# A hybrid mixer and product-key expert layer on eight cores: other places for token loads, key products, query weights and the first expert rows

**Trace summary.** The page is one execution under the profiler, slowest core; times in us unless marked ns, Lnnn a source line. Parts: engine busy times, 40 slices in busy tenths (PEclk is TensorE's granted clock), DMA queues, the critical chain, the costliest instruction groups (busy, mean ns, idle before and its releaser), DMA issues.

```text
span 636.4 us, 5571 instructions; the slowest of 8 cores (617.0 to 636.4 us)
## 1 busy us (share of the span) xinstructions
PE 446.7 (70%) x1726; PEld 209.6 (33%) x1726; DVE 325.1 (51%) x791; ACT 218.1 (34%) x556; POOL 168.6 (26%) x168
## 2 busy tenths in 40 slices
PE   3998918989959975677766765656665676566664
PEld 2886806764645532333311220111121121010000
DVE  4766925323446024585439437537646636634442
ACT  4522213322214123757322523422422423422222
POOL 3020102101142050342333343332332333332210
PEclk9998967888867876698977886676686585655555
DMA  8968082820078589799999999999999999999993
GB/s 234 335 235 312 0 258 73 266 67 31 1 225 269 183 263 334 224 324 338 333 341 334 332 335 340 344 340 330 335 338 340 338 342 338 332 336 341 342 343 131
DMA packets 27181, 172.75 MB, mean 271 GB/s; under 512 B 3984, under 2 KB 4112, under 8 KB 9104
## 3 DMA queue, kind: packets, MB, share of 16 engines
q0 software_dynamic: 18432, 134.23, 63.1%
q1 hardware_dynamic: 8720, 38.17, 17.9%
HBM read 171.86 MB, written 0.52 MB: 271 GB/s over the span
## 4 chain that ended last, share of the span: by engine, by line
DMA 39%; PE 33%; DVE 13%; issue 7%; ACT 6%; POOL 2%; SPq 0%; DVEq 0%; POOLq 0%; ACTq 0%
DMA rows<-in_table,expert 35%; PE out_ps L747 13%; PE out_ps L868 6%; DVE rows L1332 6%; DMA wq_pair<-in_wq 3%; PE wide_ps L747 2%; PE turn_ps L835 2%; PE turn_ps L718 2%; PE wide_ps L805 2%; PE turn_ps L782 1%; DMA w_kv<-in_w_kv 1%; ACT act_out L1045 1%; PE wide_ps L726 1%; PE wide_ps L765 1%; ACT diag L1048 1%
## 5 line engine op out<-in xcount | busy, mean ns | idle before, releaser
L868 PE MATMUL out_ps<-rows,diag 128*64 128x512 f32 x512 | 201.7, 882 | 128.3 <-ACT diag L1048 127.7
L1332 DVE CUSTOM_DVE_ANT_0 rows<-rows,h 128x1024 f32<-128x1024 f32 x128 | 156.1, 1224 | 165.2 <-DMA rows<-in_table,expert 163.8
L664 POOL DMA_INDIRECT rows<-in_table,expert x128 | 138.8, 1084 | 294.6 <-PE out_ps L868 223.4
L868 PEld LDWEIGHTS out_ps<-rows,diag 128*64 128x64 f32 x512 | 33.4, 175 | 261.3 <-ACT diag L1048 251.7
L1043 ACT ACTIVATE act_out<-act_in 128x1 f32<-128x1 f32 x128 | 25.9, 202 | 246.7 <-DVE act_in L1332 246.6
L1048 ACT ACTIVATE diag<-ident_dup,act_out 128x64 f32<-128x64 f32 x128 | 44.5, 348 | 4.2
L669 POOL TENSOR_TENSOR group_r<-group_r,minus_half 128x8 f32<-128x8 f32 x11 | 20.2, 1835 | 82.4 <-DVE group_r L1178 82.3
L1045 ACT ACTIVATE act_out<-act_out,gate 128x1 f32<-128x1 f32 x128 | 37.7, 294 | 4.2
L747 PE MATMUL out_ps<-w_hi,x_hi 128*128 128x512 f32 x56 | 25.0, 447 | 12.0 <-DVE w_kv_lo L1243 11.0
L835 PE MATMUL turn_ps<-wq_pair,h2T 128*64 128x256 f32 x160 | 22.6, 431 | 8.1 <-DMA wq_pair<-in_wq 8.1
L735 PE MATMUL turn_ps<-ident,qk_norm 128*128 128x128 f32 x44 | 8.7, 334 | 25.3 <-issue 25.3
(11 more groups left out here) (179 smaller groups left out, 572.0 us busy)
## 6 DMA issues: line engine op xcount, KB each, us to landing
wq_pair<-in_wq SPq DMA_DIRECT2D x3, 2048.0 KB, 16.4
w_conv<-in_w_conv SPq DMA_DIRECT2D x5, 1024.0 KB, 14.4
w_kv<-in_w_kv SPq DMA_DIRECT2D x8, 512.0 KB, 11.6
x_tok<-in_x_tok SPq DMA_DIRECT2D x8, 512.0 KB, 14.4
w_out<-in_w_out SPq DMA_DIRECT2D x1, 4096.0 KB, 14.9
wq_late<-in_wq SPq DMA_DIRECT2D x2, 2048.0 KB, 14.5
x_t<-in_x_t SPq DMA_DIRECT2D x5, 512.0 KB, 8.5
w_q<-in_w_q SPq DMA_DIRECT2D x1, 2048.0 KB, 18.3
```

The lines of the kernel that those rows point to most:

```text
L664: pool.indirect_dma_start(rows[b][:], None, table, bass.IndirectOffsetOnAxis(ap=expert[:, g:g + 1], axis=0)).then_inc(gathered[b], 16)
L868: last = pe.matmul(sum_place(g // SLOTS, half), diag[g % DIAGS][:], rows[ROW_PLACE[g]][:, D + half * HALF:D + (half + 1) * HALF], start=Fa ...
L1332: dve.tensor_tensor_reduce(out=row[:, 0:D], in0=row[:, 0:D], in1=h2[g // SLOTS][:], scale=1.0, scalar=0.0, op0=ALU.mult, op1=ALU.add, accu ...
```

**Timings so far.**

| what | before |
|---|---|
| time, median of 3 runs | 629.55 us (629.36 to 636.57) |
| the profiled execution's own time | 638.56 us |
| its span, slowest of 8 cores (core 7) | 636.4 us (617.0 to 636.4) |
| busy: TensorE, VectorE, ScalarE, GpSimd | 446.7, 325.1, 218.1, 168.6 us |
| gathered expert rows (queue q0) | 134.23 MB, 63.1% of 16 engines' span |
| other loads (queue q1) | 38.17 MB, 17.9% |
| chain that ended last | DMA 39%, PE 33%, DVE 13%, issue 7%, ACT 6%, POOL 2% |

**Task.**

```python
def hybrid_mixer(h, ...):                       # h = rmsnorm(x)
    q, k, v, cf_a, cf_gate, sc_b, sc_c, sc_x = jnp.split(h @ w_in, [...], axis=-1)
    q, k = rmsnorm(q per 64 columns), rmsnorm(k per 64 columns)
    a = rmsnorm(diff_attention(q, k, v, lam), subln_g) * (1.0 - lam_init)
    u = silu(group_layernorm(causal_depthwise_conv(cf_a * sigmoid(cf_gate), cf_dw) + cf_dw_b))
    c = sc_b * causal_depthwise_conv(sc_c * sc_x, sc_w)
    return jnp.concatenate([a, u, c], axis=-1) @ w_out

def peer(xc, wq, keys, u_tab, v_tab):           # xc = rmsnorm(x + mixer)
    q = (xc @ wq).reshape(-1, 8, 2, 128)
    sub = jnp.einsum("thcd,hcnd->thcn", q, keys)
    s_top, i_top = lax.top_k(sub, 16)
    ...                                         # 16 best of the 256 sums per head
    g = softmax(sel_s)
    act = gelu(einsum("thkd,td->thk", u_tab[eid], xc))
    return einsum("thkd,thkd->td", (g * act), v_tab[eid])    # 128 experts for each token
```

**Change tried.** Seven things move. The loads of token tiles 4 and 5 (`tokens`) wait for the projection `q` alone and stand ahead of the expert keys and of the row-wise tiles 6 and 7. `split_x` of tiles 4 and 5 stands behind `key_norm` of 2 and 3, and `constants` later. The filler places of tile 4 and of tile 5's keys in the attention are others. The keys of tiles 6 and 7 are done in turns, k by k, and the first two row buffers wait for the first half of them (`keys_halved`). Norms and turns of the keys 6 and 7 go to slots 0 to 2, the values of tile 5 to slot 0 in a wide PSUM place, those of 6 and 7 to slots 1 to 4. `QUERY_ROWS` is gone, so that four rows are gathered at first instead of six. The query weights of pair 1 go over those of pair 0 and wait for `query` 0, 0; those of pair 2 go to the second half of `wq_pair` and wait for the values of tiles 5 and 6.

```diff
-KEY_ROWS, VALUE_ROWS, QUERY_ROWS = (0, 1, 2, 3), (4, 5, 6, 7), (8, 9)
+KEY_ROWS, VALUE_ROWS = (0, 1, 2, 3), (4, 5, 6, 7)
-AT_ONCE = len(KEY_ROWS + QUERY_ROWS)
+AT_ONCE = len(KEY_ROWS)
...
-    steps += ... + [("split_x", AHEAD[2])] * (s == 0) + [("w_out", s, i) for i in range(4)]
-    steps += ... + [("split_x", AHEAD[3])] * (s == 0) + [("w_out", s, i) for i in range(4, KT)]
+    steps += ... + [("w_out", s, i) for i in range(4)]
+    steps += ... + [("split_x", AHEAD[2]), ("split_x", AHEAD[3])] * (s == 0) + [("w_out", s, i) for i in range(4, KT)]
-ROOM = {"scores": 2, "turn_probs": 1, "combine": 3, "turn_a": 1, "add_x": 2, "turn_h2": 1}
+ROOM = {"scores": 1, "turn_probs": 1, "combine": 2, "turn_a": 1, "add_x": 3, "turn_h2": 2, "copy_query": 2}
...
-    steps += [..., ("key_sums", 1), ("constants",)]
+    steps += [..., ("key_sums", 1)]
-    steps += [("q",), ..., ("split_x", 3), ("conv_in", 4)]
-    steps += keys_of(2) + [("turn_q",), ("short",), ("ln_mean",), ("token_rms", 1), ("split_x", 4), ("key_sums", 2), ("key_norm", 2)]
+    steps += [("q",), ..., ("split_x", 3), ("conv_in", 4), ("constants",)]
+    steps += keys_of(2) + [("short",), ("token_rms", 1), ("turn_q",), ("ln_mean",), ("key_sums", 2), ("key_norm", 2), ("split_x", 4)]
-    steps += keys_of(3) + [("token_rms", 2), ("split_x", 5), ("key_sums", 3), ("key_norm", 3)]
+    steps += keys_of(3) + [("token_rms", 2), ("key_sums", 3), ("key_norm", 3), ("split_x", 5)]
...
-    last = keys_of(AHEAD[2]) + keys_of(AHEAD[3])
     for step in attention_steps(0) + query_steps(0, 0):
-        if step == ("choose", 0, 0, 0):
-            steps += [x[1] for x in later]
-            steps += last
+        if step == ("copy_match", 0, 0):
+            steps += [x[1] for x in later] + [("key", n, k) for k in range(KT) for n in LATE[1:]]
             later.clear()
         put(step)
-        if step == ("choose", 0, 0, 3):
-            put(("key_sums", AHEAD[2]))
-        if step == ("choose", 0, 0, 4):
-            put(("key_norm", AHEAD[2]))
-    return steps + [("key_sums", AHEAD[3]), ("turn_k", AHEAD[2]), ("key_norm", AHEAD[3])]
+    return steps + [("key_sums", LATE[1])]
...
-    spread([x for n in LATE for x in values_of(n) + [("value_out", n)]], 0, 7)
-    at[1].insert(0, ("turn_k", TT - 1))
-    spread(query_steps(0, 1), 7, 12)
+    first, *rest = [values_of(n) + [("value_out", n)] for n in LATE]
+    at[0] += first + [("key_norm", LATE[1]), ("key_sums", LATE[2])]
+    at[1] += [("key_norm", LATE[2]), ("turn_k", LATE[1])]
+    at[2] += [("turn_k", LATE[2])]
+    spread([x for steps in rest for x in steps], 1, 5)
+    spread(query_steps(0, 1), 3, 9)
...
-    wq_places = wq_pair + wq_pair[:1] + [...]
+    wq_places = wq_pair[:1] * 2 + wq_pair[1:] + [...]
...
-            for n in range(4, TT):
-                tokens_by_row(n)
-            sp.wait_ge(*full("own"))
-            sp.dma_start(keys[:], a["keys_t"]).then_inc(keys_loaded, 16)
-            sp.wait_ge(*full("conv_in", CONV_PAIRS - 1))
+            for n in range(2, 6):
+                tokens_by_row(n)
             sp.wait_ge(*full("q"))
             for n in AHEAD[:2]:
                 tokens(n)
+            sp.wait_ge(*full("conv_in", CONV_PAIRS - 1))
             query_weights(0, 0)
+            sp.wait_ge(*full("own"))
+            sp.dma_start(keys[:], a["keys_t"]).then_inc(keys_loaded, 16)
+            for n in (6, 7):
+                tokens_by_row(n)
...
-            for n in LATE[:2]:
-                sp.wait_ge(*full("value", n))
+            sp.wait_ge(*full("query", 0, 0))
             query_weights(0, 1)
...
-            sp.wait_ge(summed, QUERY_ROWS_DONE)
+            for n in LATE[:2]:
+                sp.wait_ge(*full("value", n))
             query_weights(0, 2)
...
-                elif b in QUERY_ROWS:
-                    pool.wait_ge(*full("query", 0, 0))
+                elif b in KEY_ROWS[:2]:
+                    pool.wait_ge(keys_halved, 1)
+                elif b in KEY_ROWS:
+                    pool.wait_ge(*full("key", LATE[2]))
                 else:
-                    pool.wait_ge(*full("key" if b in KEY_ROWS else "value", TT - 1))
+                    pool.wait_ge(*full("value", LATE[2]))
...
             def glu_product():
+                dve.wait_ge(small_loaded, 16 * SMALL)
```

More of the change, by code:

```diff
@@ L61 @@
 LATE = [5, 6, 7]
-KEY_ROWS, VALUE_ROWS, QUERY_ROWS = (0, 1, 2, 3), (4, 5, 6, 7), (8, 9)
-ROWS = len(KEY_ROWS + VALUE_ROWS + QUERY_ROWS)
-OPEN, SHUT = 8, 12
+KEY_ROWS, VALUE_ROWS = (0, 1, 2, 3), (4, 5, 6, 7)
+ROWS = len(KEY_ROWS + VALUE_ROWS)
+OPEN = 8
 AHEAD_OF = 8
@@ L74, in row_places @@
     for g in range(PIECES * SLOTS):
-        free = KEY_ROWS + VALUE_ROWS * (g >= OPEN) + QUERY_ROWS * (g < SHUT)
-        b = min(free, key=lambda i: (last.get(i, -1), g >= 2, -i if g < 2 else i))
+        free = KEY_ROWS + VALUE_ROWS * (g >= OPEN)
+        b = min(free, key=lambda i: (last.get(i, -1), i))
         place.append(b)
@@ L99 @@
 GATHERS_AFTER = gathers_after()
-QUERY_ROWS_DONE = max(g for g in range(PIECES * SLOTS) if ROW_PLACE[g] in QUERY_ROWS) + 1
 W_OUT_STEPS = list(range(DA // P, KT)) + list(range(DA // P))
@@ L142, in attention_steps @@
         steps += [("outputs", s, h), ("scale", s, h)]
-    steps += [("combine", s), ("combine_squares", s), ("combine_sums", s)] + [("split_x", AHEAD[2])] * (s == 0) + [("w_out", s, i) for i in range(4)]
-    steps += [("combine_norm", s), ("turn_a", s), ("copy_a", s)] + [("split_x", AHEAD[3])] * (s == 0) + [("w_out", s, i) for i in range(4, KT)]
+    steps += [("combine", s), ("combine_squares", s), ("combine_sums", s)] + [("w_out", s, i) for i in range(4)]
+    steps += [("combine_norm", s), ("turn_a", s), ("copy_a", s)] + [("split_x", AHEAD[2]), ("split_x", AHEAD[3])] * (s == 0) + [("w_out", s, i) for i in range(4, KT)]
     return steps + [("add_x", s), ("turn_h2", s), ("copy_h2", s)]
-ROOM = {"scores": 2, "turn_probs": 1, "combine": 3, "turn_a": 1, "add_x": 2, "turn_h2": 1}
+ROOM = {"scores": 1, "turn_probs": 1, "combine": 2, "turn_a": 1, "add_x": 3, "turn_h2": 2, "copy_query": 2}
 def prologue():
@@ L165, in prologue @@
     steps += values[:10] + [("own",)] + values[10:]
-    steps += [("token_rms", 0), ("value_out", 0), ("value_out", 1), ("key_sums", 0), ("conv_in", 0), ("key_norm", 0), ("key_sums", 1), ("constants",)]
+    steps += [("token_rms", 0), ("value_out", 0), ("value_out", 1), ("key_sums", 0), ("conv_in", 0), ("key_norm", 0), ("key_sums", 1)]
     steps += [("conv_in", 1), ("turn_k", 0), ("key_norm", 1), ("glu",), ("taps", 0), ("conv_in", 2), ("turn_k", 1), ("taps", 1)]
-    steps += [("q",), ("split_x", 2), ("taps", 2), ("q_norm",), ("conv_in", 3), ("taps", 3), ("split_x", 3), ("conv_in", 4)]
-    steps += keys_of(2) + [("turn_q",), ("short",), ("ln_mean",), ("token_rms", 1), ("split_x", 4), ("key_sums", 2), ("key_norm", 2)]
+    steps += [("q",), ("split_x", 2), ("taps", 2), ("q_norm",), ("conv_in", 3), ("taps", 3), ("split_x", 3), ("conv_in", 4), ("constants",)]
+    steps += keys_of(2) + [("short",), ("token_rms", 1), ("turn_q",), ("ln_mean",), ("key_sums", 2), ("key_norm", 2), ("split_x", 4)]
     steps += values_of(2) + [("value_out", 2), ("turn_k", 2), ("ln_var",)]
-    steps += keys_of(3) + [("token_rms", 2), ("split_x", 5), ("key_sums", 3), ("key_norm", 3)]
+    steps += keys_of(3) + [("token_rms", 2), ("key_sums", 3), ("key_norm", 3), ("split_x", 5)]
     steps += values_of(3) + [("value_out", 3), ("token_rms", 3)]
@@ L197, in prologue @@
     fill(2)
-    last = keys_of(AHEAD[2]) + keys_of(AHEAD[3])
     for step in attention_steps(0) + query_steps(0, 0):
-        if step == ("choose", 0, 0, 0):
-            steps += [x[1] for x in later]
-            steps += last
+        if step == ("copy_match", 0, 0):
+            steps += [x[1] for x in later] + [("key", n, k) for k in range(KT) for n in LATE[1:]]
             later.clear()
         put(step)
-        fill(ROOM.get(step[0], 0))
-        if step == ("choose", 0, 0, 3):
-            put(("key_sums", AHEAD[2]))
-        if step == ("choose", 0, 0, 4):
-            put(("key_norm", AHEAD[2]))
+        fill(ROOM.get(step[0], 0) + (step == ("scores", 0, 0)))
     assert not ahead and not later
-    return steps + [("key_sums", AHEAD[3]), ("turn_k", AHEAD[2]), ("key_norm", AHEAD[3])]
+    return steps + [("key_sums", LATE[1])]
 PROLOGUE = prologue()
@@ L245, in psum_jobs @@
     places = {"W": 2, "T": 2, "K": 1, "V": 1}
-    special = {("key", 1): "V", ("value", 0): "W", ("value", 1): "W", ("key", TT - 1): "W"}
+    special = {("key", 1): "V", ("value", 0): "W", ("value", 1): "W",
+               ("key", LATE[1]): "T", ("key", LATE[2]): "W", ("value", LATE[0]): "W"}
     kind = {"own": "T", "conv_in": "T", "q": "W", "turn_q": "T", "key": "K", "value": "V", "turn_k": "T", "ln_mean": "T",
@@ L308, in build @@
     places = [over.sb(f"rows{i}", [P, 2 * D]) for i in range(8)]
-    rows = places[0:2] + places[4:6] + places[2:4] + places[6:8]
```

(18 more changed lines are left out.)

**After the run.** Run time went down by 4.1%.

| | before | changed |
|---|---|---|
| time, median | 632.0 us (629.36 to 636.57, 4 runs) | 605.68 us (604.08 to 610.27, 4 runs) |
| ratio of the changed to the one before | | 0.9588, 95% interval 0.9502 to 0.9674 |
| span of the profiled execution, slowest core | 636.4 us (core 7) | 608.1 us (core 2) |
| chain: DMA, PE, DVE, issue | 39%, 33%, 13%, 7% | 41%, 33%, 13%, 6% |

The changed kernel is 4.1% faster, and the time lies in the forecast range.

What follows compares the result with a forecast made beforehand. TensorE's order sets the pace up to the first gathers, expert rows at 337 GB/s from about 230 us. Gains 12 + 5 + 4 + 6 = 27 us; 629.5 - 27 = 602.5 us, forecast 603 us, range 594 to 615.

Steps and rivals of the forecast that it cites:

- The halt at 81 us: TensorE idle 17 us from 81.5 us; tiles 4 and 5 issued earlier, split behind the norm, leave 5 us: 12 us gained.
- The ramp: First gathers, from 182 us: filled gap, norms behind first dot, gathers after half the keys, less four first rows: 5 us.
- Pair 2's query weights: On the chain for 16.45 us while rows flowed, about 5 us of stream lost; loading them sooner gains 4 us.
- Pair 1's query weights: Their 2.1 MB load in idle time ahead of the gathers, taking 6 us at 337 GB/s out of the row stream.

Runs made afterwards that it cites:

- the early part alone: Kernel before with token tiles 4 and 5 loaded earlier, their splits behind the key norms and constants later; 630.45 us against 630.39 us, ratio 1.0000.
- the early part undone: Changed kernel with the order of first loads, the splits and the constants as before; 613.86 us, ratio 0.9838 to the kernel before.

**Why the prediction was right in its number, and where it was not.**

The forecast was 603 us (594 to 615), and the changed kernel took 605.68 us, and 607.80 us when it was run again on a second chip (632.0 and 626.13 us before). The main cause of the gain is that the change fills two idle times of TensorE ahead of the stream of expert rows: a halt at 81 us fell from 17 to 7 us, and the idle time in the ramp, the stretch of the first gathers, is gone. A third part comes from query weights that are loaded ahead of the full stream. TensorE's granted clock differed from core to core ahead of the stream, near 1.00 or near 0.81 of full speed. On cores at the high clock (a mean of 0.766 or more over the kernel) the span fell from 620.5 to 594.4 us, 26.1 us: 14 us by the early order of loads and splits, 12 us by what comes behind it. On the second chip the low clock left 18.3 us of these 26 on the slowest core.

- **The halt at 81 us, forecast at 12 us: right.** TensorE stood still for 17 us, as the split of token tile 4, loaded late, stood ahead of a key norm. With the loads and splits moved alone the halt fell to 7.1 us, the first gather came 13 to 14 us sooner, and cores at the high clock ended 13.7 us sooner. With the new order of the loads alone the halt was 5.4 us and these cores ended 12.0 us sooner, so the late load was the cause; what is left is VectorE's work.
- **The ramp, forecast at 5 us: the right place, too small.** With the key norms of tiles 6 and 7 put back ahead of the first dot product, the first weighted sum came 7.5 us later, the last values 7.1 us later, and the kernel took 620.81 us; that is 7 us by cores at the low clock and 9 us by the slowest core. The prediction had counted the two gathers after half the keys and the filled gap together and taken a part back for the four first rows. Without the move of the norms, the rest of the later part gained only 2 us up to the last values. In the changed kernel the first gather stands 2 to 6 us later than with the early part alone, and yet the last values end 5 to 9 us sooner.
- **Pair 2's query weights, which TensorE had to wait for inside the stream, forecast at 4 us: the size about right, the reason not shown.** With these weights issued late again, as before, a wait of 17.4 us was back on the chain and the cores ended 3 to 7 us later. The DMA engines stayed 0.96 busy or more during the wait. Their 2.1 MB, loaded in the full stream and not in the ramp, are 6.2 us at 337 GB/s (an estimate), as much as one core lost behind its ninth gather; the wait and the bytes were not told apart.
- **Pair 1's query weights, forecast at 6 us as bytes taken out of the stream: the step was misread.** Before, they were loaded in the ramp, not in the full stream: the DMA engines moved 208 GB/s there with a share of 0.62, and TensorE set the pace, so there was no full stream to take them from. What they would cost in that ramp was not run. The ramp of the changed kernel is fuller: with these weights issued behind the values of tile 5, its DMA share rose from 0.83 to 0.99, the fifth to seventh dot products came 4.5, 9.4 and 2.6 us later, the last values did not move by more than 0.1 us, and the end came 2 to 6 us later.
- **The step that failed is one that the prediction doesn't have: the clock.** It took TensorE's speed as given. With only the early loads and splits moved, the kernel took 630.45 us against 630.39 us, though its cores at the high clock ended 13.7 us sooner; 22 of its 40 core spans were at the low clock and ended at 626.3 us. In the kernels that keep the 17 us halt, 1 of 88 and 4 of 56 core spans (the kernel before, on either chip) and 3 of 32 (the changed kernel with the early part undone) were at the low clock. With the halt cut to 5 to 7 us it was 22 of 40, 31 of 40 (the order of the loads alone), 26 of 32 (the changed kernel on the second chip) and 54 of 56 in the three kernels that undo one later edit of the changed one, but 2 of 32 in the executions of the result. A core at the low clock pays 10 us (604.5 against 594.4 us) to 15 us (626.3 against 611.6 us).

The sum of 27 us was near the 26 us that cores of one clock show, in part by luck: the ramp was taken too small, and the 6 us of pair 1 were taken from a stream that was not full. For what comes behind the halt the sum had 15 us, and 12 were measured. The measured 24 to 26 us (605.68 us from 629.55 or 632.0 us) came in executions with hardly any core of the changed kernel at the low clock, while the kernel before had four of eight at 0.81 in its profiled one; the 18.3 us on the second chip are the sum less the clock.

The Trainium skill ("TensorE: Matmul & The Clock Gate", Part 1) says that when three cores of a die run dense matmuls, a peak-current limiter takes the whole die to 13/16 of the full clock. The value agrees with these traces (0.81). That the whole die goes does not: with only the early loads and splits moved, cores 0 and 1 were at 1.00 and cores 2 and 3 of the same die at 0.81. And in the profiled execution of the changed kernel all eight cores were at 0.98 to 1.00 from 100 to 140 us, with TensorE busy for 37.4 of the 40 us.

**What to carry to other kernels.**

An engine that stands still for a long time is to be followed to the instruction at the head of another engine's list that waits for a load: here one split of a token tile, loaded late, held four engines, and moving the load or the split ends it. Where idle time is filled on all cores at once, price the clock as well as the work: look at each core's granted clock, compare cores of the same level, and remember that the slowest core is the metric. Before pricing bytes that are moved, read the DMA share of the stretch that they leave and of the one that they enter, the latter in the changed kernel: the ramp before stood at 0.62, and that of the changed kernel at 0.83, where 2.1 MB more pushed dot products back by up to 9.4 us.

**What the hardware showed that was not expected.**

From 100 to 140 us TensorE's granted clock stood at 0.78 to 0.83 on 40 of the 72 profiled core spans, between the two levels of 1.2 and 2.4 GHz, and at 0.94 or more on the other 32. Cores went to the lower value in pairs (0 and 1, 2 and 3, 4 and 5, 6 and 7), two pairs of one die at different values in one execution. In the changed kernel all cores were at 0.95 to 1.00 from 60 to 80 us, where the halt begins, with TensorE busy for 16 to 19 us; behind the 7 us halt, eight of eight cores stood at 0.81 from 100 us in one profiled execution, and in the other two fell at 140 us and six not at all. After a halt of 16 to 18 us, all eight cores of the changed kernel with its early part undone were back at 0.90 to 1.00 from 100 to 120 us and at 1.00 up to 160 us. That cores fall more often behind a short halt is what the counts say; that the halt is the reason isn't shown. It isn't the only condition: the kernel before had four cores at 0.81 in its profiled execution, two of them already from 60 to 80 us, ahead of the halt, and the changed kernel hardly any in its first four timed ones. What else decides wasn't found.
